# Constant matmuls in two waits of TensorE ahead of a mixture-of-experts stage

## The chip, the cores and the metric

One NeuronCore of one Trainium2 chip runs the whole program in one launch. The metric is the device time of one execution in microseconds (us). A core has five engines that run their own instruction streams and meet at semaphores: TensorE (PE in the profile, its weight loads apart as PEld), VectorE (DVE), ScalarE (ACT), GpSimd (POOL) and SyncE (SP), which here issues nearly all the loads from device memory. The profile also gives the clock that TensorE was granted, as a share of full speed: 1.00 is 2.4 GHz and 0.50 is 1.2 GHz.

## What is computed

One layer of a hybrid decoder for 256 tokens of width 1024, in float32. A mixer (gated DeltaNet, stick-breaking attention and a gated linear recurrence, merged by gates) is followed by a layer norm, and then by a grouped mixture of experts: 16 experts in 4 groups; each token takes its best group and in it the best two experts. Cut to what matters here:

```
x = layer_norm(ALPHA * x + mixer(x))
scores = softmax(x @ w_router)
sel = scores + b_router                      # best group of four experts, then the top two in it
gate = the two chosen scores, scaled to sum 1
h = silu(x @ w1[e]) * (x @ w3[e])            # e = 0..15, inner width 512
x = layer_norm(ALPHA * x + sum_e (h * gate[:, e]) @ w2[e])
```

## The kernel before

The program is written by hand, engine by engine; each engine's list of instructions is in the order of the code, and what runs when is decided by the semaphores alone. It has two stages.

The **mixer** takes up the first 345 us. Its last part on TensorE is the product with `w_out` (L1118 and L1126), into PSUM banks 0 to 3, followed by the transposes of the normed rows and the router's products (`router_product`, L1097). VectorE and ScalarE then compute the softmax and the choice of experts: two rankings by comparison (`ranks`, L1556), whose result is `mask_r` (L1574), 32 numbers to a partition that say which of the 16 experts each token takes. The rankings' chain has nothing for TensorE to do, so it waits at L1137 (`mask_ready`).

With `mask_r` TensorE computes each token's place in its expert's list by four small products with constant matrices (L1139 to L1142: `strict_r` is a strict triangle of ones, `ones_r` is all ones). VectorE first ends another task in its queue, the low part of the split of the normed rows (`xhat_lo(1)`, L1577, computed at L1527), then reads the places (L1586 on), finds the number of rounds (`rounds_i`, one round here), and writes the first pick (`pick_set(0)`, L1594, computed at L1581), a matrix of zeros and ones that picks 64 tokens for each of four experts. TensorE waits for the split rows, for the count (`rounds_ready`, L1146), loads the count into a register (L1147) and waits for the pick (L1200). VectorE goes on to the gates and then seeds PSUM banks 0 to 3 with the residual rows (L1602 to L1608); the four seedings count up the semaphore `seeded`.

The **mixture of experts** runs over 8 pairs of experts. For every second pair `gather` (L1149, the products at L1154) is 32 products that gather the tokens of four experts into banks 4 to 7; ScalarE and VectorE copy them out. Each pair then takes 12 half blocks of weights of 1 MB: 4 of `w1`, 4 of `w3`, 4 of `w2`; the products (L1169) use two of them at a time, for the two experts of a pair, 16 products to each two. After the last use of two blocks TensorE counts up `used`. `scatter` (L1194) adds the results into banks 0 to 3.

The 96 half blocks come through 19 places in on-chip memory. SyncE issues the loads in order (`load_half`, L368). Up to load 16 they wait for stages of the mixer; loads 17 and 18 wait for `seeded` (L452), as their places hold the rows that VectorE reads there; and from load 19 on, load k waits until TensorE has used the block that was in its place before:

```
            sp.wait_ge(S["seeded"], 2 * TC)
            load_half(17)
            load_half(18)
            for k in range(PLACES, HALVES):
                sp.wait_ge(S["used"], (k - PLACES) // 2 + 1)
                load_half(k)
```

At the end VectorE and ScalarE norm the rows in banks 0 to 3, and SyncE stores them.

Of the kernel before, what the change touches and what calls it, by code (L numbers as in the profile page):

```python
# [87 lines left out]
def hybrid_layer(nc: bass.Bass, x, w_in, dn_conv_w, dn_a_log, dn_dt_bias, dn_norm_w, lru_conv_w,  # L88
# [3 lines left out]
    with ExitStack() as ctx:  # L92
# [10 lines left out]
        def bc(ap, axis, n):  # L103

            a = ap.unsqueeze(axis)
            shape = list(a.shape)
            shape[axis] = n
            return a.broadcast_to(shape)


        def again(name, shape, off, dt=F32R):

            return nc.alloc_sbuf_tensor_at(name, shape, dt, offset=off)
# [53 lines left out]
        strict_r = again("strict_r", [P, P], negtri_at)  # L167
        ones_r = again("ones_r", [P, P], negtri_at + 4 * P)
# [90 lines left out]
        def bank(b):  # L259
            return ps[:, b, :]  # L260
# [557 lines left out]
        def _(pe):  # L818
            mm = nc.tensor.matmul
# [77 lines left out]
            for k in range(KD):  # L897
                for n, (a, b) in enumerate(((ba_hi, xh), (ba_hi, xl), (ba_lo, xh))):
                    last = mm(ps[0:8, 7, 0:T], a[:, k, :], b[:, k, :], start=(k == 0 and n == 0),
                              stop=(k == KD - 1 and n == 2))  # L900
# [12 lines left out]
            for c in range(TC):  # L913
                mm(bank(7)[:, 272 + 4 * c:276 + 4 * c], upper[:], g[:, 4 * c:4 * c + 4],
                   start=True, stop=True)
            for c in range(TC):
                for h in range(DN_H):
                    last = mm(heads(3 + c)[:, h, :],
                              g[:, 4 * c + h:4 * c + h + 1].broadcast_to([P, P]), upper[:],
                              start=True, stop=True)  # L920
# [5 lines left out]
            for n in range(2):  # L926
# [4 lines left out]
                for b in range(2):  # L931
                    last = mm(bank((5, 3)[n] + b), ones[:], norms[:, n, b * 512:(b + 1) * 512],
                              start=True, stop=True)
# [16 lines left out]
            for c in range(TC):  # L950
                for h in range(DN_H):
                    last = mm(bank(3 + 2 * c + h // 2).rearrange("p (a b t) -> p a b t", a=2, b=2)[:, h % 2],
                              qk[:, h, 0, c * P:(c + 1) * P], qk[:, h, :, c * P:(c + 1) * P],
                              start=True, stop=True)
# [3 lines left out]
            for c in range(TC):  # L958
# [6 lines left out]
               start=True, stop=True).then_inc(S["rts_psum"], 1)  # L965
# [3 lines left out]
            for n in range(len(LEVELS)):  # L969
                for c in range(TC):  # L970
# [3 lines left out]
                    for h in range(DN_H):  # L974
                        last = mm(heads(3 + 2 * c)[:, h, :], AT[:, c, h, :], M[:, c, h, :],  # L975
                                  start=True, stop=True)
                    last.then_inc(S["inv_x"], 1)
                run_unit(13 + n, (0,))
                for c in range(TC):
                    pe.wait_ge(S["inv_xs"], TC * n + c + 1)  # L980
                    for h in range(DN_H):
                        last = mm(heads(4 + 2 * c)[:, h, :], MT[:, c, h, :], XS[:, c, h, :],  # L982
                                  start=True, stop=True)
# [61 lines left out]
            for k in range(SB_H + 2):  # L1045
                if k < SB_H:
                    if k >= 3:
# [6 lines left out]
                       skip_group_check=True).then_inc(S["z_psum"], 1)  # L1054
                    for u in TURN_UNITS[k]:
                        run_unit(u)
                if 1 <= k <= SB_H:
# [4 lines left out]
                       skip_group_check=True)  # L1062
                    mm(zb[:, P:T], negones[:], zs[:, h, T:T + P], start=False, stop=True,
                       skip_group_check=True).then_inc(S["r_psum"], 1)
                if k >= 2:
# [5 lines left out]
                       skip_group_check=True)  # L1071
                    last = mm(yb[:, P:T], vS[:, 1, h * SB_D:(h + 1) * SB_D], att[:, h, T:T + P],
                              start=False, stop=True, skip_group_check=True)
# [3 lines left out]
            for i in range(N_UPS):  # L1077
                n = i // 2
# [26 lines left out]
            for kh in range(2):  # L1105
                pe.wait_ge(S["merged_split"], kh + 1)
                for c in range(TC):
                    for n in range(2):
# [7 lines left out]
                        for k in range(4):  # L1116
                            for part in (mh, ml):
                                mm(bank(2 * c + n), part[:, k, :], wh[:, k, :],  # L1118
                                   start=(kh == 0 and k == 0 and part is mh), stop=False,
                                   skip_group_check=True)  # L1120
# [4 lines left out]
                        for k in range(4):  # L1125
                            last = mm(bank(2 * c + n), mh[:, k, :], wl[:, k, :], start=False,  # L1126
                                      stop=(kh == 1 and k == 3), skip_group_check=True)
# [6 lines left out]
            router_product(1)  # L1134


            pe.wait_ge(S["mask_ready"], 1)  # L1137
            m0, m1 = mask_r[:, 0:N_EXP], mask_r[:, N_EXP:2 * N_EXP]
            mm(bank(5)[:, 0:32], strict_r[:], mask_r[:], start=True, stop=False, skip_group_check=True)  # L1139
# [1 line left out]
            mm(bank(5)[:, 32:48], ones_r[:], m0, start=True, stop=False, skip_group_check=True)  # L1141
            mm(bank(5)[:, 32:48], ones_r[:], m1, start=False, stop=True, skip_group_check=True  # L1142
               ).then_inc(S["pos_psum"], 1)

            pe.wait_ge(S["x1_split"], TC)
            pe.wait_ge(S["rounds_ready"], 1)  # L1146
# [556 lines left out]
```

## Time and profile before

| what | value |
|---|---|
| time, median of 3 runs (lowest to highest) | 581.33 us (581.22 to 583.52) |
| the profiled execution: own time, span | 581.85 us, 580.1 us |
| mean granted clock of TensorE | 0.979 |
| TensorE, busy share of the span | 91% |
| VectorE, ScalarE, GpSimd, busy share | 42%, 37%, 39% |
| loads and stores, mean over the span | 255 GB/s |
| instructions on TensorE | 3413 products, 3413 weight loads |

The span runs from the first to the last instruction; the time holds 1.75 us more, which lie around it. Times in rows of the trace are us from the span's start. A busy TensorE is not one at its peak: products overlap, so a row's mean duration is longer than the distance from one product to the next, and that distance at either clock is what counts.

### The profile page before, as it was taken

To read this page: it belongs to the slowest core of one execution; us is meant where nothing else is said; L and a number is where in the kernel's file an instruction comes from. 1 tells how busy PE (TensorE), PEld (TensorE's weight loads), DVE (VectorE), ACT (ScalarE), POOL (GpSimd) and SP (SyncE) were. 2 spreads that over 40 slices of the span, in tenths; PEclk is the share of its full clock that TensorE was granted. 3 is DMA by queue.
4 is the path that set the end of the run, shared out by engine and by line. 5 is a ranking of instruction groups with operands and counts; after the bars stand their busy time and mean duration, and the time that the engine had idled before them with its cause. 6 is when DMAs were issued, how large, how long until landed. Compare 5 with 4: busy or idle time off the path is not lost.

```text
span 580.1 us, 8369 instructions
## 1 busy us (share of the span) xinstructions
PE 529.7 (91%) x3413; PEld 391.2 (67%) x3413; DVE 243.7 (42%) x374; ACT 217.1 (37%) x264; POOL 224.6 (39%) x195
## 2 busy tenths in 40 slices
PE   4999999999999999999868875999999999999881
PEld 3999979999998988988868765334543534344230
DVE  3499527522121994245797479020211212021106
ACT  3353692352454657678951244010201201020102
POOL 7376797736436784647699800000000000000000
PEclk9999999999999999999989995999999999999997
DMA  8755643433242443245777739999999999999981
GB/s 239 221 171 141 185 134 103 146 97 123 73 146 73 146 146 130 89 146 178 258 289 268 312 132 385 400 425 419 423 419 421 420 421 420 421 420 421 423 332 72
DMA packets 55580, 147.79 MB, mean 255 GB/s; under 512 B 6269, under 2 KB 37110, under 8 KB 43254
## 3 DMA queue, kind: packets, MB, share of 16 engines
q1 hardware_dynamic: 54166, 145.94, 66.6%
q0 software_dynamic: 288, 1.05, 0.5%
q8 instruction: 27, 0.44, 0.3%
q10 hardware_dynamic: 1088, 0.26, 0.2%
q14 instruction: 11, 0.09, 0.1%
HBM read 146.19 MB, written 1.05 MB: 254 GB/s over the span
## 4 chain that ended last, share of the span: by engine, by line
PE 63%; POOL 7%; DMA 5%; DVE 5%; ACT 4%; issue 2%; DVEq 0%; ACTq 0%; POOLq 0%
PE ps L1169 25%; PE ps L852 12%; POOL w_lo L535 7%; PE ps L863 6%; DMA ring<-in_moe_w_dram 5%; PE ps L1154 3%; PE ps L823 3%; PE ps L1194 2%; PE ps L1118 2%; PE ps L982 2%; PE ps L975 2%; ACT w_hi L567 1%; PE ps L1126 1%; DVE qk L1449 1%; PE ps L1052 1%
## 5 line engine op out<-in xcount | busy, mean ns | idle before, releaser
L535 POOL TENSOR_TENSOR w_lo<-ring,w_hi 128x512 fp32r<-128x512 f32 x136 | 183.6, 1382 | 105.5 <-ACT w_hi L567 105.2
L852 PE MATMUL ps<-xh,w_hi 128*128 128x256 f32 x480 | 121.9, 293 | 6.2 <-ACT w_hi L567 4.2
L852 PE MATMUL ps<-xl,w_hi 128*128 128x256 f32 x480 | 118.2, 285 | 0.0
L852 PEld LDWEIGHTS ps<-xh,w_hi 128*128 128x128 f32 x480 | 93.0, 194 | 8.4 <-issue 5.0
L852 PEld LDWEIGHTS ps<-xl,w_hi 128*128 128x128 f32 x480 | 93.1, 194 | 0.5 <-issue 0.5
L1169 PE MATMUL ps<-ring,qk 128*64 128x512 f32 x320 | 84.5, 593 | 1.5 <-DMA ring<-in_moe_w_dram 1.5
L567 ACT ACTIVATE w_hi<-ring 128x2048 fp32r<-128x2048 f32 x36 | 68.9, 1914 | 29.5 <-PE ps L863 17.5
L863 PE MATMUL ps<-xh,w_lo 128*128 128x256 f32 x480 | 64.6, 285 | 0.0
L863 PEld LDWEIGHTS ps<-xh,w_lo 128*128 128x128 f32 x480 | 60.1, 191 | 0.5 <-POOL w_lo L535 0.2
L1169 PEld LDWEIGHTS ps<-ring,qk 128*64 128x64 f32 x320 | 27.1, 137 | 46.2 <-issue 45.8
L1169 PE MATMUL ps<-ring,yT 128*64 128x512 f32 x168 | 49.8, 596 | 0.2 <-ACT yT L796 0.2
L1638 DVE TENSOR_TENSOR yT<-yT,ps 128x512 f32<-128x512 f32 x8 | 5.5, 688 | 102.4 <-PE ps L1169 102.4
L1169 PE MATMUL ps<-dn,qk 128*64 128x512 f32 x112 | 42.7, 593 | 1.3 <-DMA tmp<-in_moe_w_dram 1.3
L1650 DVE SCALAR_TENSOR_TENSOR y_slot_lo<-ps,small,y_slot_hi 128x512 fp32r<-128x512 f32 x16 | 12.0, 751 | 57.2 <-ACT y_slot_hi L803 57.2
L803 ACT ACTIVATE y_slot_hi<-ps,small 128x512 fp32r<-128x512 f32 x16 | 11.0, 688 | 55.0 <-PE ps L1169 55.0
L1169 PEld LDWEIGHTS ps<-ring,yT 128*64 128x64 f32 x168 | 15.1, 137 | 23.6 <-issue 22.3
L796 ACT ACTIVATE yT<-ps 128x512 f32<-128x512 f32 x8 | 4.8, 598 | 65.9 <-PE ps L823 65.9
L852 PE MATMUL ps<-held,w_hi 128*128 128x256 f32 x96 | 24.7, 295 | 4.1 <-issue 4.1
L1169 PEld LDWEIGHTS ps<-dn,qk 128*64 128x64 f32 x112 | 13.1, 137 | 19.7 <-issue 19.7
L1169 PE MATMUL ps<-tmp,qk 128*64 128x512 f32 x56 | 25.3, 594 | 0.0
L535 POOL TENSOR_TENSOR w_lo<-ring,out_hi 128x512 fp32r<-128x512 f32 x16 | 24.7, 1576 | 0.3
L852 PE MATMUL ps<-y_lo,w_hi 128*128 128x256 f32 x96 | 24.3, 291 | 0.0
(318 smaller groups left out, 861.1 us busy)
## 6 DMA issues: line engine op xcount, KB each, us to landing
ring<-in_moe_w_dram SPq DMA_DIRECT2D x61, 1024.0 KB, 19.6
dn<-in_moe_w_dram SPq DMA_DIRECT2D x20, 1024.0 KB, 21.5
ring<-in_w_in_dram SPq DMA_DIRECT2D x18, 1024.0 KB, 5.8
ring<-in_w_merge_dram SPq DMA_DIRECT2D x12, 1024.0 KB, 5.3
tmp<-in_moe_w_dram SPq DMA_DIRECT2D x10, 1024.0 KB, 19.7
xin<-in_moe_w_dram SPq DMA_DIRECT2D x5, 1024.0 KB, 24.1
ring<-in_w_out_dram SPq DMA_DIRECT2D x4, 1024.0 KB, 5.8
ring<-in_w_up_dn_dram SPq DMA_DIRECT2D x2, 1024.0 KB, 5.0
```

The costliest lines, as they stand in the source:

```text
L535: last = nc.gpsimd.tensor_tensor(w_lo[:, n % RAW_SLOTS, part], raw_unit(n)[:, part], hi_place(n)[:, part].bitcast(F32), ALU.subtract)
L567: nc.scalar.activation(hi_place(n), raw_unit(n), ACT.Copy).then_inc(S["hi_ready"], 1)
L823: return nc.tensor.transpose(dst, src, ident[0:k, 0:k])
L852: mm(dst[j], wh[:, k, o:o + P], rhs[:, k, :], start=(k == 0 and rhs is x_hi and j % 2 == 0), stop=False, skip_group_check=True)
L863: last = mm(dst[j], wl[:, k, o:o + P], x_hi[:, k, :], start=False, stop=(k == ks - 1), skip_group_check=True)
L975: last = mm(heads(3 + 2 * c)[:, h, :], AT[:, c, h, :], M[:, c, h, :], start=True, stop=True)
L982: last = mm(heads(4 + 2 * c)[:, h, :], MT[:, c, h, :], XS[:, c, h, :], start=True, stop=True)
L1118: mm(bank(2 * c + n), part[:, k, :], wh[:, k, :], start=(kh == 0 and k == 0 and part is mh), stop=False, skip_group_check=True)
L1154: last = mm(bank(4 + q)[:, k * SET:(k + 1) * SET], part[:, c, 2 * q + k, :], pick_r[:, c, :], start=(k == 0 and c == 0 and part is x1h), s ...
L1169: last = mm(dst[e * SLOTS:(e + 1) * SLOTS, :], lhsT[:, half * steps + k, e * SLOTS:(e + 1) * SLOTS], w[:, k, n * 512:(n + 1) * 512], start ...
L1194: last = mm(bank(2 * c + half), pickT[:, i % 2, c * P:(c + 1) * P], part[:, half * 512:(half + 1) * 512], start=False, stop=False, skip_gr ...
L1650: stt(y_slot_lo[:, part], bank(6 + half), slot_gate[:, i % 2:i % 2 + 1], y_slot_hi[:, part].bitcast(F32), ALU.mult, ALU.subtract).then_inc ...
```

## The change

A helper is added that issues products of `ones_r` with the strict triangle, repeated four times by its access pattern to 512 columns, into PSUM bank 7. It is called with 16 ahead of the wait for `mask_ready`, and with 8 behind the four products of the places, ahead of the waits for the split rows and the count. Nobody reads what they write: the gather's first product into bank 7 starts a new sum there. Nothing else is changed; the waits and the other engines' instructions are as before.

```diff
             router_product(1)
 
 
+            def keep_running(n):
+
+                for _ in range(n):
+                    mm(bank(7), ones_r[:], bc(strict_r[:], 1, 4), start=True, stop=True, skip_group_check=True)
+
+            keep_running(16)
             pe.wait_ge(S["mask_ready"], 1)
             m0, m1 = mask_r[:, 0:N_EXP], mask_r[:, N_EXP:2 * N_EXP]
             mm(bank(5)[:, 0:32], strict_r[:], mask_r[:], start=True, stop=False, skip_group_check=True)
...
             mm(bank(5)[:, 32:48], ones_r[:], m1, start=False, stop=True, skip_group_check=True
                ).then_inc(S["pos_psum"], 1)
+            keep_running(8)
 
             pe.wait_ge(S["x1_split"], TC)
             pe.wait_ge(S["rounds_ready"], 1)
```

## Rows read from the trace of the kernel before

**Rows 1.** Chain of waits in order of time: start us, us, engine, tile, line.
```profile
325.02 1.81 PE ps L1118 x8
...
354.61 0.70 DVE pick_r L1581
355.57 6.43 PE ps L1154 x32
362.00 13.91 PE ps L1169 x64
...
408.49 4.02 PE ps L1154 x32
...
534.92 27.40 DMA ring<-in_moe_w_dram
562.36 3.68 PE ps L1169 x16
```

**Rows 2.** Busy time by stretch, around two idle times of TensorE; then PEclk, DMA share, GB/s.
```profile
296.00:298.00 2.00, 0.00 (x0) 0.00 (x0) 1.93 (x3) 2.00 (x2) 2.00 (x2) 1.00 1.01 426
298.00:300.00 2.00, 0.02 (x1) 0.05 (x1) 1.97 (x2) 1.67 (x1) 2.00 (x2) 0.87 0.96 394
...
345.20:347.20 2.00, 0.00 (x0) 0.00 (x0) 1.75 (x6) 0.36 (x2) 0.00 (x0) 1.00 1.00 414
347.20:347.40 0.20, 0.00 (x0) 0.00 (x0) 0.17 (x1) 0.20 (x1) 0.00 (x0) 0.65 1.06 451
...
355.40:360.80 5.40, 5.23 (x24) 5.24 (x25) 5.20 (x10) 2.04 (x4) 0.00 (x0) 0.50 1.00 422
360.80:361.00 0.20, 0.20 (x3) 0.20 (x2) 0.20 (x1) 0.00 (x0) 0.00 (x0) 0.72 0.31 123
```

**Rows 3.** Timeline of TensorE and VectorE around the places: start us, us, instruction, [idle before].
```profile
351.49 2.01 DVE L1527 TENSOR_TENSOR xl<-xin,xh 128x1024 fp32r<-128x1024 f32 x1
...
351.50 0.40 PE L1139 MATMUL ps<-mask_r,strict_r 128*128 128x32 f32 x1 [6.32 <-DVE mask_r L1574]
...
352.17 0.36 PE L1142 MATMUL ps<-mask_r,ones_r 128*128 128x16 f32 x1
353.53 0.17 DVE L1587 TENSOR_REDUCE small<-ps 128x1 f32<-128x16 f32 x1
...
356.15 0.41 PE L1154 MATMUL ps<-pick_r,xh 128*128 128x256 f32 x1
...
356.37 0.41 PE L1154 MATMUL ps<-pick_r,xl 128*128 128x256 f32 x1
```

**Rows 4.** Instructions of line 1147: the load of the count, with its duration in ns.
```profile
L1147 PEldq TENSOR_LOAD <-rounds_i x1: 493/493/493, 354.5 to 354.5; - x1
```

**Rows 5.** Timeline of SyncE: issues of weight loads, start of the first, us until the last.
```profile
347.07 14.40 SPq L371 DMA_DIRECT2D dn<-in_moe_w_dram  x2
361.53 0.42 SPq L371 DMA_DIRECT2D xin<-in_moe_w_dram  x1
365.62 3.76 SPq L371 DMA_DIRECT2D ring<-in_moe_w_dram  x3
```

**Rows 6.** Busy time by stretch, as in rows 2: the load stream around and after the gather.
```profile
361.00:362.00 1.00, 1.00 (x11) 0.86 (x11) 0.71 (x2) 0.91 (x2) 0.00 (x0) 1.00 0.08 33
362.00:364.00 2.00, 2.00 (x10) 0.69 (x12) 0.69 (x1) 1.06 (x3) 0.00 (x0) 1.00 0.90 254
364.00:372.00 8.00, 8.00 (x40) 2.71 (x38) 0.00 (x0) 0.60 (x1) 0.00 (x0) 1.00 1.02 412
372.00:540.00 168.00, 166.96 (x824) 70.08 (x820) 29.96 (x48) 23.55 (x39) 0.00 (x0) 1.00 1.01 421
```

**Rows 7.** Timeline of TensorE near the end: two starts of 16 products each.
```profile
547.39 3.65 PE L1169 MATMUL ps<-ring,qk 128*64 128x512 f32 x16 [1.31 <-DMA ring<-in_moe_w_dram]
...
552.35 0.61 PE L1169 MATMUL ps<-dn,qk 128*64 128x512 f32 x1 [1.31 <-DMA tmp<-in_moe_w_dram]
```

**Rows 8.** Waits of TensorE from 362 us to the end: us in total, times, longest.
```profile
PE ps L1169 <- DMA ring<-in_moe_w_dram: 1.8, 3, 1.3
PE ps L1169 <- DMA tmp<-in_moe_w_dram: 1.3, 1, 1.3
```

## The prediction

> **What bounds the kernel now.** I read the chain of waits first, since it says what the end hangs on [rows 1]. From the first pick (354.61) it runs through the gather (6.43 us for 32 products), then through TensorE's expert products until 534.92, then through a weight load of 27.40 us, then the last 16 products from 562.36. Read as it stands, it says that TensorE sets the pace from 355 to 535, so that 2 us saved in the gather would be 2 us off the end. The load at its end makes me doubt this, so I read the stream of weights next.
>
> The stretches [rows 6] show the loads at 421 GB/s and a DMA share of 1.01 through all of 372 to 540, with no hole. A block of 1024 KB is 1.049 MB, which at 421 GB/s is 2.49 us. The last load took 27.40 us from issue to landing, eleven times that: it stood in a queue that was full. So TensorE's `used`, which let the load be issued, did not decide when it landed. Near the end TensorE itself waits for loads, 1.8 and 1.3 us, 3.1 in all [rows 8], and its groups of 16 products start at 547.39 and 552.35 [rows 7]. That is 4.96 us apart, the time of two blocks at the stream's rate (2 x 2.49 = 4.98), while the products take 3.65.
>
> The stream's end can be worked out. It stops at 361 to 362 (share 0.08, rows 6), because loads 17 and 18 wait for `seeded`: SyncE issues load 17 at the end of the 14.40 us that begin at 347.07, so just after 361.1, and load 18 at 361.53 [rows 5]. From load 17 on there are 79 blocks, and two loads for the last norm of half a block each, so 80 x 2.49 = 199.2 us. They start to flow at 362; 362 to 364 ran at 254 GB/s (0.8 us lost against 421) and 364 to 372 at 412 (0.2 lost) [rows 6]. 362 + 199.2 + 1.0 = 562.2, and the chain has the last products start at 562.36. **The end is the start of load 17 plus the bytes at the rate of the stream**, and both lie outside TensorE.
>
> Now the place of the change. TensorE stands idle for 6.32 us before the places' products at 351.50 [rows 3], so from 345.2, and for 3 us before the gather at 355.57. The clock falls about 2.1 us into the first of these: 1.00 until 347.20, 0.65 between 347.20 and 347.40 [rows 2]. It stays at 0.50 until the gather has run for over 5 us, and rises at about 360.9 [rows 2]. So most of the gather runs at 1.2 GHz: products of 256 columns start 0.21 us apart [rows 3], and the 32 take 6.43 us, where the next gather, at full clock, takes 4.02 [rows 1].
>
> **The change part by part.** It adds 24 products of 512 columns, 16 and 8, and removes nothing. Duration at full clock: 8 products of that width in 1.81 us (L1118, rows 1), 0.226 each. At half clock: twice the 0.215 of the gather's 256 columns, 0.43 each.
>
> *The first 16.* At full clock 3.6 us, from 345.2 to 348.8, inside the idle time that ends at 351.50. At half clock 6.9 us, to 352.1; the places' products, which now end at 352.53 [rows 3], would end at about 353.1. VectorE reads the places only at 353.53, since the split at L1527 holds it until 353.50 (351.49 + 2.01, rows 3). Cost nothing either way; the cover is 1 us. I take full clock, as TensorE has been dense until 345.2 and goes on without a gap.
>
> *The next 8.* At full clock 1.8 us, from 352.4 to 354.2, before the count is loaded at 354.5 [rows 4] and the pick is done at 355.3 (354.61 + 0.70, rows 1). Cost nothing. At half clock 3.4 us, to 355.8, and the gather would start 0.3 late; if the load of the count also came only behind them, it would start 1.3 late (from load to gather is 355.57 - 354.5 = 1.1 now). I take the first: before them lies only a gap from 348.8 to 351.50, 2.7 us. Whether the clock falls in it the trace leaves open: in one idle time it fell after 2.1 us, in another after about 3.7 (idle through 296 to 298, clock 1.00; 0.87 on average over 298 to 300, so down at 299.7; rows 2).
>
> *The gather.* Between 6.43, nothing gained, and 4.02, a gain of 2.41. I take 4.02, since the 8 products end only 1.4 us before it. It then ends at 359.6 in place of 362.0.
>
> The Trainium skill, page "TensorE: Matmul & The Clock Gate", section "Why this matters for your kernels", asks that TensorE be kept busy without long gaps between bursts of matmuls, as throughput drops otherwise. By that rule the sum is 581.85 - 2.41 = 579.4. The trace agrees about the clock (2.1 us idle, then 0.50) and disagrees about the sum, as follows.
>
> *What comes of the 2.41.* `used` counts up 2.4 us earlier all through the stage, so load 19 is issued at about 363.2 in place of 365.62 [rows 5], and so are the later ones. But loads 17 and 18 (2.1 MB) keep the stream full until 367.9 (0.51 MB by 364, then 1.59 MB at 412 GB/s), and the time at which load 17 starts is VectorE's, whose work from 351.49 to `seeded` waits for nothing that the change moves. Earlier issues only lengthen the queue. Upper bound of the gain here: the 1.0 us lost at the start of the stream; lower bound none. I take none, as the loss lies mostly at 362 to 364, where only loads 17 and 18 can run in either kernel. The 2.41 turn up late in the stage as more waiting for loads, 3.1 + 2.4 = 5.5 us, and the last products still start at 562.4.
>
> **Sum.** 0 + 0 - 2.41 + 2.41 = 0 against the profiled execution's own 581.85 (span 580.1 and 1.75 around it), which lies 0.5 above the median of 581.33. On the median: 581.3, no change. Alone the forecast spans 580.3 (the 1.0 us) to about 582 (the scatter of such runs).
>
> **Rivals.**
> - *The gain reaches the end.* For it: the chain and the page's rule. Against it: the stream without a hole and the 3.1 us that TensorE already waits. 581.33 - 2.41 = 578.9. This asks that earlier issues raise the rate of a stream whose share is 1.01.
> - *The products don't hold the clock.* It falls in the gap after 348.8, or the constants don't count as work, and the gather stays near 6.4 us. For it: the clock once fell 2.1 us into a gap, and this gap has 2.7. Time: 581.3 again, as the gather's end decides nothing.
> - *Slower: TensorE comes late and the stream runs dry.* The 8 products run at half clock, the count is loaded behind them (gather 1.3 late), and the gather stays at half clock to its end (7 of its products ran at full clock before; 0.65 more). Load 19 is then issued 1.95 late, at 367.6. A load flows about 1 us after its issue (361.1 to 362), so the stream is dry once load 19 comes after 366.9, 1.3 us later than now. That is the point from which it decides. Beyond it lie 0.65 us: 582.0; if the first 16 also make the places 0.6 late, 582.6. Against it: TensorE would have to be at half clock through 4 us of unbroken products.
>
> **How the numbers follow.** Forecast 0.79, the gain at the end 0.07, a clock that isn't held 0.10, the dry stream 0.04. The first and third give the same time. A measurement of this kernel tells about 0.5%, or 2.9 us, from no change; even the rival with the full gain lies at 0.41%, just inside. So same 0.93, faster 0.04 (the full gain and a little more), slower 0.03 (a dry stream with worse than I worked out). The range goes from 578.8, which takes in the full gain, to 583.0, which takes in the dry stream and most of the runs' scatter (581.22 to 583.52 before).
>
> **What would show it.** Right: 16 products from 345.2, about 0.226 apart; the clock at 1.00 where it was 0.50 from 355.4 to 360.8; the gather's 32 products in about 4.0 us, ending near 359.6; `seeded` and load 17 still at 361.1; load 19 near 363.2; TensorE's waits for loads in the stage up from 3.1 to about 5.5; the last load issued about 2.4 earlier and landing about 2.4 later after its issue; last products near 562.4. Wrong: last products near 560 with a stream above 421 GB/s or with a shorter hole at 361; or a gather that starts after 356 with a second hole in the stream near 367.

## The result, and the profile after

| | before | changed |
|---|---|---|
| median of 15 runs each, us | 582.06 | 580.85 |
| ratio, with its 95% interval | | 0.9980 (0.9971 to 0.9989) |
| the same kernels in a later set, median of 35 and 11 runs | 582.00 | 581.32 |
| ratio of that set | | 0.9989 (0.9979 to 0.9999) |

The change makes the kernel faster by 0.1 to 0.2%, 0.6 to 1.2 us: less than the 0.5% that the prediction called a change, inside its range, and more than the nothing that it took for the likeliest value.

The chain of waits of the changed kernel, in order of time (start us, us, engine, tile, line; the change moves all lines from 1137 on by six or seven):

```profile
355.67 0.70 DVE pick_r L1588
356.63 4.08 PE ps L1161 x32
360.71 13.91 PE ps L1176 x64
...
535.37 27.19 DMA ring<-in_moe_w_dram
562.61 3.68 PE ps L1176 x16
```

Against [rows 1]: the gather takes 4.08 us in place of 6.43, and yet the last products start at 562.61 in place of 562.36. The profiled execution's mixer also ended later: the pick starts at 355.67, 1.06 later than before. Of this, 0.81 lies ahead of all that the change touches (load 10 is issued at 342.77, before at 341.96). Busy time by stretch (then PEclk, DMA share, GB/s) shows in its first row what goes with it: the clock stood at 0.66 on average from 10 to 20 us, where before's profile has 1.00. Profiles with 0.66, 0.83 and 1.00 there came up among the kernels below, whatever the edit; they issue load 10 at 342.8, 341.6 and 342.0 on average. The times follow: the 7 of the change's 26 executions with the mean clock of this profile (0.977) took 581.68 to 582.11 us, the others 580.30 to 581.64, so a median depends on how many of them came up. So distances within a profile are compared below, not times from its start.

```profile
10.00:20.00 10.00, 7.82 (x44) 7.85 (x45) 4.87 (x4) 3.97 (x3) 1.44 (x6) 0.66 1.05 298
345.20:347.20 2.00, 2.00 (x11) 1.81 (x11) 1.24 (x7) 0.13 (x2) 0.00 (x0) 0.63 0.95 397
349.00:351.50 2.50, 2.35 (x10) 1.53 (x9) 2.22 (x11) 2.46 (x2) 0.00 (x0) 0.97 1.02 433
355.40:360.80 5.40, 4.17 (x34) 4.05 (x36) 5.16 (x11) 2.92 (x7) 0.00 (x0) 1.00 1.02 428
361.00:362.00 1.00, 1.00 (x8) 0.31 (x6) 1.00 (x2) 0.77 (x2) 0.00 (x0) 1.00 0.79 320
362.00:364.00 2.00, 2.00 (x12) 0.70 (x10) 1.45 (x3) 0.00 (x0) 0.00 (x0) 1.00 0.49 98
364.00:372.00 8.00, 8.00 (x40) 2.73 (x38) 0.00 (x0) 0.60 (x1) 0.00 (x0) 1.00 1.00 410
372.00:540.00 168.00, 166.71 (x822) 70.09 (x818) 30.21 (x48) 23.52 (x39) 0.00 (x0) 1.00 1.01 421
```

The clock in the gather is 1.00 where it was 0.50 [rows 2]. The stream of loads still has its hole, one us later, at 362, and still runs at 421 GB/s from 372 to 540 [rows 6]. The clock did fall once, at about 345.7 (0.63 on average over 345.2 to 347.2), just ahead of the 16 products, and rose again during them, at about 349.1. The timeline of TensorE and VectorE shows what that cost:

```profile
345.97 5.39 PE L1140 MATMUL ps<-strict_r,ones_r 128*128 128x512 f32 x16
...
352.42 2.13 DVE L1534 TENSOR_TENSOR xl<-xin,xh 128x1024 fp32r<-128x1024 f32 x1
...
352.44 0.28 PE L1145 MATMUL ps<-mask_r,strict_r 128*128 128x32 f32 x1 [1.09 <-DVE mask_r L1581]
...
352.91 2.07 PE L1140 MATMUL ps<-strict_r,ones_r 128*128 128x512 f32 x8
354.59 0.17 DVE L1594 TENSOR_REDUCE small<-ps 128x1 f32<-128x16 f32 x1
```

The 16 take 5.39 us, partly at half clock, and end 1.09 us ahead of the places' products: the idle time covers them. So it is in all four profiles with the 16 and 0.66 at 10 to 20 us; in the six others with the 16 they ran at full clock and took 3.92 or 3.93 us. The 8 take 2.07 us at full clock and end before the count is known. VectorE reads the places at 354.59, when its split ends, as before [rows 3].

SyncE's issues, in two parts of its timeline:

```profile
362.19 0.33 SPq L371 DMA_DIRECT2D dn<-in_moe_w_dram  x1
...
362.58 0.42 SPq L371 DMA_DIRECT2D xin<-in_moe_w_dram  x1
...
364.33 3.76 SPq L371 DMA_DIRECT2D ring<-in_moe_w_dram  x3
...
528.83 4.31 SPq L371 DMA_DIRECT2D dn<-in_moe_w_dram  x2
533.19 2.14 SPq L371 DMA_DIRECT2D xin<-in_moe_w_dram  x1
535.37 3.44 SPq L371 DMA_DIRECT2D ring<-in_moe_w_dram  x1
```

Load 19 comes 2.14 us after load 17 (364.33 - 362.19), where it came 4.48 after it before. Late in the stage an issue itself takes 2.1 us or more, where it took 0.33 at 362; I read this as SyncE held up at a full queue. TensorE's waits from 362 us on:

```profile
PE ps L1176 <- DMA ring<-in_moe_w_dram: 2.8, 3, 1.3
PE ps L1176 <- DMA tmp<-in_moe_w_dram: 1.6, 2, 1.3
```

They come to 4.4 us, from 3.1 [rows 8]. And from the issue of load 17 to the last products it is 562.61 - 362.19 = 200.42 us; before it was 562.36 - 361.14 = 201.22. The stretch that the prediction held fixed is 0.8 us shorter.

### The profile page after: what moved, and what is told of

Read it like the earlier page. It is cut to its first block, busy times and chain, and to the rows that moved or that the text cites. A ratio compares the mean times of both kernels' runs of the same rounds, so it can differ in the third digit from the quotient of the medians.

```text
span 580.4 us, 8417 instructions
## 1 busy us (share of the span) xinstructions
PE 536.5 (92%) x3437; PEld 396.6 (68%) x3437; DVE 243.5 (42%) x374; ACT 217.0 (37%) x264; POOL 224.4 (39%) x195
## 4 chain that ended last, share of the span: by engine, by line
PE 63%; POOL 7%; DVE 5%; DMA 5%; ACT 4%; issue 2%; DVEq 0%; ACTq 0%; POOLq 0%
PE ps L1176 25%; PE ps L852 12%; POOL w_lo L535 7%; PE ps L863 6%; DMA ring<-in_moe_w_dram 5%; PE ps L1161 3%; PE ps L823 3%; PE ps L1201 2%; PE ps L1118 2%; PE ps L982 2%; PE ps L975 2%; ACT w_hi L567 1%; PE ps L1126 1%; DVE qk L1456 1%; PE ps L1052 1%
## 5 line engine op out<-in xcount | busy, mean ns | idle before, releaser
L796 ACT ACTIVATE yT<-ps 128x512 f32<-128x512 f32 x8 | 4.8, 598 | 65.9 <-PE ps L823 65.9
L794 ACT ACTIVATE yT<-ps 128x512 f32<-128x512 f32 x8 | 4.8, 597 | 53.6 <-PE ps L1176 53.6
```

## The experiments

Three theories were set against each other. *Stream*: the end is the start of load 17 plus the bytes at the stream's rate, and the gain is a better filled start of the stream. *TensorE*: a part of the gather's 2.4 us reaches the end by TensorE itself. *Layout*: the gain has nothing to do with when the expert products start. "Distance" below is that from the issue of load 17 to the last group of products, and "lag" that from load 17 to load 19, both from the profile of the run. A ratio is estimated from all executions of both kernels and need not be the quotient of the two medians.

**The expert products held back** (the changed kernel, TensorE):

```diff
                 for q in range(4):
                     gather(q)
+                pe.wait_ge(S["xgT_act"], r * (2 * SETS + 2) + 2)
+                for _ in range(11):
+                    mm(bank(4), ones_r[:], bc(strict_r[:], 1, 4), start=True, stop=True, skip_group_check=True)
```

> The changed kernel with 11 more constant products between the gather and the first expert products, about 2.35 us at 0.213 each, so that the clock is held but the expert products start about when they did before. The measured gain of the change is 1.2 us (582.06 to 580.85). Stream theory (the end is the start of load 17 plus the bytes; the gain comes from load 19 being issued earlier, which fills the start of the stream): back to 581.6 to 582.1. TensorE theory (a part of the 2.4 us saved in the gather reaches the end): back to 582.1. Layout theory (the gain has nothing to do with when the expert products start): 580.9.

Measured 582.19 against 581.75 of before beside it, ratio 1.0013 (1.0004 to 1.0022). The gather took 4.10 us at full clock; the lag was 4.67 and the distance 200.88. With the clock held and the expert products as late as before, the gain is gone. The layout theory falls. (That the kernel is a little slower than before, no theory asked for, and the distance, shorter than before's 201.22, doesn't show it.)

**The loads held back, TensorE left alone** (the changed kernel, SyncE):

```diff
-                sp.wait_ge(S["used"], (k - PLACES) // 2 + 1)
+                sp.wait_ge(S["used"], (k - PLACES) // 2 + 2)
```

> The changed kernel with each load from 19 on waiting for one more use (3.4 us later if nothing else holds it); TensorE's instructions are the same. Load 19 then comes about 5.6 us after load 17 in place of 2.1 (before: 4.5). Stream theory: the start of the stream loses what the change gave it and perhaps a little more, 582.0 to 582.5. TensorE theory: TensorE's own start is kept, so 580.9 to 581.2.

Measured 582.62 against 581.75, ratio 1.0013 (1.0004 to 1.0022). TensorE began the expert products at 359.63, after a gather of 4.08 us, so it kept all its gain; the time is none the better for it, and TensorE waits 4.9 us for loads from 362 on. The TensorE theory falls. The stretches show the place, at 368 to 370:

```profile
361.00:362.00 1.00, 1.00 (x8) 0.34 (x6) 0.90 (x3) 0.00 (x0) 0.00 (x0) 1.00 0.10 41
362.00:364.00 2.00, 2.00 (x12) 0.67 (x10) 0.49 (x1) 0.00 (x0) 0.00 (x0) 1.00 0.83 246
...
366.00:368.00 2.00, 2.00 (x12) 0.72 (x10) 0.00 (x0) 0.60 (x1) 0.00 (x0) 1.00 1.08 393
368.00:370.00 2.00, 2.00 (x12) 0.66 (x10) 0.00 (x0) 0.00 (x0) 0.00 (x0) 1.00 0.87 319
```

Load 19 was issued at 366.69, 5.57 us after load 17, and the stream dips to 319 GB/s where loads 17 and 18 end.

**The expert products held back by far more** (44 products in place of 11 in the first edit).

> The changed kernel with 44 more constant products between the gather and the first expert products, about 9.4 us, so that the expert products start 7.0 us later than before the change. Stream theory: the stream runs dry once load 19 comes more than about 1.3 us later than before, so 7.0 - 1.3 = 5.7 us over 582.06, about 587.8, with a second hole in the stream between 368 and 375. TensorE theory: 580.85 + 9.4 = 590.3.

Measured 589.16, ratio 1.0130 (1.0115 to 1.0146). The stretches:

```profile
368.00:370.00 2.00, 2.00 (x10) 1.69 (x9) 0.00 (x0) 0.00 (x0) 0.00 (x0) 1.00 0.39 164
370.00:372.00 2.00, 2.00 (x11) 0.75 (x11) 0.00 (x0) 0.00 (x0) 0.00 (x0) 1.00 0.01 4
372.00:374.00 2.00, 2.00 (x12) 0.64 (x10) 0.00 (x0) 0.00 (x0) 0.00 (x0) 1.00 0.00 0
374.00:376.00 2.00, 2.00 (x12) 0.72 (x10) 0.00 (x0) 0.00 (x0) 0.00 (x0) 1.00 0.34 70
```

The second hole is there. The 44 took 10.0 us, not 9.4, and the lag was 12.14, which is 7.66 above before's 4.48. Less the cover of 1.3 us that the prediction worked out, 6.36; the distance, 207.56, is 6.34 above before's. The time lies 1.4 us above the expected: 0.6 by the longer delay, and the profile is of the kind with the late mixer (0.66 of the clock from 10 to 20 us).

**The seeding earlier** (the changed kernel; VectorE's four gate instructions, 0.85 us, moved from ahead of the seeding to behind it).

```diff
-            step(tt(tk, score, mask, ALU.mult))
...
                     stt(bank(2 * c + n), ln_gb[:, 1, part], ALPHA, xhat[:, c, part], ALU.mult, ALU.add
                         ).then_inc(S["seeded"], 1)
+            step(tt(tk, score, mask, ALU.mult))
...
```

> The changed kernel with VectorE's four small gate instructions moved behind the seeding, so that the semaphore seeded and with it load 17 come 0.85 us earlier; TensorE's times are the same up to the expert products. Stream theory: 0.85 us faster than the changed kernel, about 580.0. TensorE theory and layout theory: no change, 580.9.

Measured 579.92 against 581.75, ratio 0.9974 (0.9962 to 0.9987): the lowest of all the kernels, on 6 runs. The distance is 200.48 with a lag of 3.01, the changed kernel's, but load 17 is issued 8.91 us after the split's start (361.46 - 352.55) in place of 9.77. TensorE's work is the same, so a time below the changed kernel's speaks for the stream theory; as the two ran in different sets and their intervals overlap, the size of 0.85 is not shown.

**The change once more.**

> The changed kernel itself once more, beside the runs of the kernel before on this chip. Of the profiles so far two kinds stand beside each other: with the clock at half rate for some 7 us in the stretch from 10 to 20 us the mixer ends 0.85 us later (the changed kernel's first profile is of this kind, the one of before is not). Stream theory: 0.3 to 1.2 us faster than before, and from the issue of load 17 to the last products 200.4 us (before 201.2). TensorE theory: 1.2 us faster. Layout theory: 1.2 us faster whatever load 19 does.

581.32 against 582.00, ratio 0.9989; distance 200.27 at a lag of 2.14. It agrees with the stream theory, and says that the 1.2 us of the first set is the upper side.

**The last norm's loads held back** (the changed kernel, SyncE).

```diff
             sp.wait_ge(S["pickT_psum"], n_rounds * SETS)
+            sp.wait_ge(S["used"], 6 * PAIRS - 1)
```

> The changed kernel with the two loads for the last norm (1 MB together) issued only when TensorE is at its last group of 16 products, so that they can't run among the last weights. If the last weights share the stream with them (0.4 MB of 1.05 were left when the last weights had landed), the last products start up to 1.5 us earlier and the end comes up to 1.5 us earlier, 579.4 to 580.7; if the last weights go first anyway, no change; if the norm then waits for them, up to 2 us slower.

Measured 581.78 against 582.00, ratio 0.9996 (0.9986 to 1.0006), beside 581.32 for the change itself. Distance 200.43. These loads take nothing from the last weights that can be measured. With them out of the way the stretches show how the weights alone come to their end:

```profile
556.00:558.00 2.00, 2.00 (x13) 1.26 (x13) 0.00 (x0) 0.60 (x1) 0.00 (x0) 1.00 1.03 430
558.00:559.00 1.00, 1.00 (x8) 0.31 (x6) 0.00 (x0) 0.00 (x0) 0.00 (x0) 1.00 0.79 328
559.00:560.00 1.00, 1.00 (x6) 0.29 (x4) 0.00 (x0) 0.00 (x0) 0.00 (x0) 1.00 0.57 238
560.00:561.00 1.00, 1.00 (x6) 0.14 (x2) 0.00 (x0) 0.00 (x0) 0.00 (x0) 1.00 0.14 57
```

The busy share of the DMA engines falls over some three us, and the last products start at 561.30: the stream does not end all at once, as bytes over rate would have it.

**GpSimd scales the rows before the seeding**, with the gate instructions behind it, on the changed kernel and on the kernel before. The two kernels scaled both halves so:

```diff
+            step(nc.gpsimd.tensor_scalar(ln_gb[:, 0, :], ln_gb[:, 0, :], ALPHA, None, ALU.mult))
+            for c in range(TC):
+                pool.wait_ge(S["x1_split"], c + 1)
+                nc.gpsimd.tensor_tensor(xhat[:, c, :], xhat[:, c, :], ln_gb[:, 0, :], ALU.mult
+                                        ).then_inc(S["scaled"], 1)
...
-                step(stt(xhat[:, c, :], xhat[:, c, :], ALPHA, ln_gb[:, 0, :], ALU.mult, ALU.mult))
+                dve.wait_ge(S["scaled"], c + 1)
```

> The changed kernel with the gate instructions behind the seeding and the scaling of the rows ahead of the seeding (two instructions of 1.23 us on VectorE) done by GpSimd, which is idle then; seeded comes near 358 in place of 361.1, before the earlier loads have all landed, so the hole in the stream at 361 to 362 goes. Stream theory: about 1.5 to 1.9 us faster than the changed kernel, some 579.0. TensorE theory: no change from the changed kernel, 580.7.

> The same two edits on the kernel before, so without the constant products. Stream theory: loads 17 and 18 are through at about 366, and load 19 still comes at about 365.6, 0.7 too late for a full stream, so it gains 1.0 to 1.5 us on the kernel before (580.3 to 580.9) and stays 1 us or more behind the same edits with the constant products. TensorE theory: no change from before.

Measured 582.26 and 581.61 against 582.00, ratios 1.0009 (1.0000 to 1.0018) and 0.9999 (0.9989 to 1.0008). Neither gain came, and the one with the constant products is no better than the other. The timeline of the first says why:

```profile
353.26 2.34 POOL L560 TENSOR_TENSOR xin<-xin,dn 128x1024 f32<-128x1024 f32 x1 [9.32 <-DVE xl L1540]
353.43 2.20 DVE L1601 TENSOR_SCALAR small<-over,small 128x4 f32<-128x4 f32 x1
```

While GpSimd multiplies, a VectorE instruction on 4 elements takes 2.20 us in place of 0.23, and it lies ahead of the count and the pick. The gather starts at 357.2 in both, about 5.4 us long in both, so the constant products no longer held the clock either, and load 19 comes 6.8 us after load 17: the stream's start was moved ahead and its second part moved back. As a test of the early seeding these two failed.

**The same with the first half alone**, which GpSimd scales at 341 to 344; the second stays with VectorE.

> The changed kernel with the gate instructions behind the seeding, as in the run that moved them alone, and with GpSimd scaling only the first half of the rows, at 341 to 344, where its work met no work of VectorE that it slowed; the scaling of the second half stays on VectorE. seeded should come 0.85 + 1.23 = 2.1 us earlier, near 359.0 if the mixer ends as in the kernel before, ahead of the end of the earlier loads, so that the hole at 361 to 362 closes. The pick is not later. Stream theory: 1.2 to 1.9 us faster than the changed kernel, 579.0 to 579.8, with 1.0 us or less lost in the stream after load 17 in place of 1.5. TensorE theory: as the changed kernel, 580.9 to 581.3.

> The same edits on the kernel before, without the constant products. Load 17 near 359.0 and load 19 still near 365.6, 6.6 us later; what load 17 gains is partly lost again, as a stream with load 19 more than 5.6 us behind load 17 runs dry (in the runs with late loads one us later cost one us from there). Stream theory: 0.3 to 1.2 us faster than before, 580.6 to 581.5, and 1 us or more behind the same edits with the constant products. TensorE theory: as before, 581.8.

Measured 580.80 and 581.73 against 581.90, ratios 0.9979 (0.9968 to 0.9990) and 0.9997 (0.9984 to 1.0010). The order of the medians is the expected one, early seeding being worth more where load 19 follows; the intervals overlap, and neither gain has the expected size. In the stretches of the first the hole is nearly gone:

```profile
360.00:361.00 1.00, 1.00 (x8) 0.36 (x6) 0.12 (x1) 0.72 (x2) 0.00 (x0) 1.00 0.81 336
361.00:362.00 1.00, 1.00 (x8) 0.36 (x6) 0.90 (x2) 0.00 (x0) 0.00 (x0) 1.00 0.73 229
362.00:364.00 2.00, 2.00 (x12) 0.64 (x10) 0.37 (x1) 0.00 (x0) 0.00 (x0) 1.00 1.00 401
```

Yet the kernel is no faster, as far as the intervals tell, than the one with the gate instructions moved alone, or the change itself. From the first load of this stage's stream (load 10) to the last products it is 219.16 us; before 220.40, in the two profiles of the change 219.84 and 219.75. The filled hole gives 1.2 us against before (from 361 to 364, 232 GB/s x us are missing from 421, where 722 were missing before [rows 6]), and 1.24 arrive. What is missing is the gain of the change on top of it. Against the change load 17 came earlier and load 19 did not: the lag is 4.27, nearly before's 4.48. So this run may have the gain of the hole without that of the short lag. The kernel with the gate instructions moved alone, with a lag of 3.01 and 460 missing from 361 to 364, has the shortest such distance of these kernels, 218.92, which agrees. Without the constant products (lag 5.64) the profile has 219.51 us, 0.9 less than before, though the median shows no gain.

**The 16 and the 8 apart** (the changed kernel without one of the two calls).

> The changed kernel with the first 16 constant products alone. Between the places' products and the gather TensorE is idle for 3.0 us. If the first 16 hold the clock through the places' products, and such a gap doesn't always drop it (in the kernel before it fell 2.1 us into one gap and 3.7 us into another), the gather takes 4.1 us in some executions and 5 to 6.5 in others: 580.8 to 581.7. If the 8 are what counts, the gather is at 6.4 and the time that of before.

> The changed kernel with the last 8 alone. The clock falls in the 6.3 us of idle time, the 8 run at half clock, 3.4 us, and end at about 355.9; the gather starts 0.3 us late or, if the load of the count waits for them, 1.3 us late, at half clock at first; with dense work from 351.5 on the clock rises some 5.4 us later, near 357 (in the kernel before: from 355.5 to 360.9), so the gather takes some 4.5 to 5 us and ends near 361: 581.0 to 581.9.

Measured against 581.90: the 16 alone 581.79, ratio 0.9999 (0.9991 to 1.0008); the 8 alone 581.08, ratio 0.9983 (0.9973 to 0.9993). The 8 alone do what both do. With the 16 alone the clock fell in the gap behind them:

```profile
348.00:350.00 2.00, 1.17 (x6) 0.63 (x4) 1.79 (x8) 1.98 (x2) 0.00 (x0) 1.00 1.02 430
350.00:352.00 2.00, 0.30 (x2) 0.30 (x2) 1.73 (x9) 0.75 (x1) 0.00 (x0) 0.78 1.00 418
352.00:354.00 2.00, 0.73 (x4) 0.63 (x3) 1.93 (x3) 0.00 (x0) 0.00 (x0) 0.50 1.03 434
```

and the gather took 6.55 us at a lag of 4.60. With the 8 alone they ran at half clock right into the gather, as the chain shows:

```profile
352.11 3.61 PE ps L1140 x8
355.72 4.30 PE ps L1160 x32
360.02 10.01 PE ps L1175 x45
```

TensorE is dense from 351.1 on, the clock rises at about 356.7, early in the gather, and load 19 comes 2.87 us after load 17. The gather did wait for the 8: it follows them in the chain, 1.48 us behind the start of the pick (354.24), where it follows after 0.96 with both calls (356.63 - 355.67). That is 0.5 us, near the 0.3 of the prediction's case at half clock; its other case, 1.3 us, did not come about, as the count was loaded at 354.1, while the 8 ran.

The lags and distances side by side, for the kernels in which load 17 was not moved ahead by more than the gate instructions:

| kernel | lag, us | distance, us |
|---|---|---|
| the change, two profiles | 2.14, 2.14 | 200.42, 200.27 |
| the change, last norm's loads late | 2.17 | 200.43 |
| the 8 alone | 2.87 | 200.31 |
| the change, gate instructions behind | 3.01 | 200.48 |
| before | 4.48 | 201.22 |
| the 16 alone | 4.60 | 201.36 |
| expert products held back (11) | 4.67 | 200.88 |
| loads held back | 5.57 | 201.07 |
| expert products held back (44) | 12.14 | 207.56 |

Five profiles with a lag up to 3 us have a mean distance of 200.38, the four from 4.5 to 5.6 one of 201.13: 0.75 us apart, within the gain of 0.6 to 1.2. From there to the last row 6.57 us more of lag cost 6.49. Two things weaken the table. The five have 0.66 or 0.83 as the clock from 10 to 20 us, the four 1.00, so that the profiles alone can't tell the lag from what goes with that. The times speak against this rival: in the later set the change's three executions with a mean clock of 0.991 (that of the runs with 11 products and with the loads held back, whose profiles have 1.00 there) took 580.99 to 581.08 us, and the twelve of before at 0.979, that of its profile, 581.68 in the median, 0.6 more. And the lag alone doesn't fix the distance: the two kernels in which GpSimd scaled both halves have lags of 6.80 and 6.81 and distances of 203.23 and 202.07.

## Why the prediction was right, and where it missed

- **The end is set by the stream of weights, not by TensorE**: held. TensorE kept its whole gain in the run with the loads held back, and the time was that of before or worse. The chain alone, which names TensorE for 355 to 535, would have said 2.4 us. The number by itself shows little of this: the range took in the full gain as well as none, so it is these runs that decide.
- **The gather at 4.02 us**: held, 4.08. The 16 at full clock, "as TensorE has been dense until 345.2": missed. The clock fell at about 345.7, while TensorE ran the router's products of 16 columns, and the 16 took 5.39 us in place of 3.6; the cover that the prediction gave them (the idle time to 351.50) took it. In six of the ten profiles with the 16 it held, with 3.92.
- **What comes of the 2.41: "upper bound of the gain here: the 1.0 us lost at the start of the stream ... I take none"**: this is the step that missed. The mechanism was right, its size was off: about 0.75 by the distances, 0.6 to 1.2 by the times. I had argued that only loads 17 and 18 can run there. But load 19 now comes 2.1 us behind load 17, while those two are still starting up. Averaged over the DMA engines, 1.47 us of the stream (the bytes missing from 421 GB/s) are lost in the 24 us from load 17 on, against 1.68 before; that is 0.2 of the 0.80 between these two profiles. Another 0.2 are lost less from 180 us on, and 0.4 are no loss of rate: from load 17 to the start of the last products 83.66 MB had moved, before 83.83. Why the last weights land with less moved stays open. The last norm's loads aren't it, as their run shows. That run also shows the DMA engines' share falling over some three us at the end; whether the engine with most left to do sets the landing, and whether the change brings their ends closer together, no run shows.
- **The waits go from 3.1 to 5.5**: 4.4. TensorE's expert products start 2.34 us earlier against load 17 (1.48 before it in place of 0.86 behind it), and the stream gives 0.80 back, which leaves 3.1 + 1.5 = 4.6.
- **The last load issued 2.4 earlier and landing 2.4 later after its issue**: missed. It took 27.19 us to land (27.40 before) and was issued only about 0.6 earlier against load 17. Late in the stage SyncE's issues take 2.1 us each, and did so before; that TensorE's earlier `used` finds a full queue there is my reading of it.
- **The dry stream**: the rival didn't come about, but its terms were right. Its point of decision, 1.3 us later than before, and a us for a us from there, gave 6.36 us for the run that forced it, where 6.34 were measured. So close a match is in part luck: two profiles with lags of 4.60 and 4.67 lie 0.48 apart.
- **A reading of [rows 2]**: an average clock of 0.87 over 298 to 300 puts the fall in the second idle time at 299.5, not 299.7. Nothing rests on it.

The Trainium skill, page "TensorE: Matmul & The Clock Gate", section "Why this matters for your kernels", asks that TensorE be kept busy without long gaps. The rows of the change agree that this held the clock (1.00 through the gather, 0.50 before); the run with the loads held back shows that the time does not follow from the clock where another resource sets the end.

## What to carry to other kernels

A chain of waits that runs through a busy engine and then through a load that took eleven times its own transfer names the wrong owner; work out the stream's end from its start, its bytes and its rate. An earlier consumer was worth little here, 0.6 to 1.2 of 2.4 us, and what went with the gain was the first load that it set free at the start of the stream, while the queue was short; later in the stage TensorE waited instead. For the clock of a burst the products right ahead of it counted: 8 gave all the gain that both calls gave, and 16 further ahead gave nothing that could be measured. By themselves the 8 did not keep the clock but let it rise early in the burst.

## What was not expected of the hardware

- The split of VectorE (128x1024) took 2.13 to 2.16 us in all nine profiles in which TensorE ran constant products at full clock beside it, 2.01 to 2.02 in the four with TensorE's clock at half and no constant products beside it, and 2.06 with those products at half clock. It lies ahead of `seeded`, so the change costs 0.12 us there, in a stretch that the prediction held fixed. What they share was not looked for.
- A GpSimd multiplication of 128x1024 stretched a VectorE instruction on 4 elements beside it from 0.23 to 2.20 us, in both kernels in which GpSimd scaled both halves.
- With the same instructions ahead of it the clock came out in different ways. The gap of 2.5 us behind the 16 dropped it in the profile with the 16 alone, some 2 us after their end at 349.2, so still ahead of the place where the 8 would have run. It did not drop it in five profiles with both calls and the same gap: in four (11 products held back, loads held back, last norm's loads held back, GpSimd with the first half) it stood at 1.00 from 346 to 362, in the fifth (GpSimd with both halves) until 356.7, in the longer wait for the pick.
